# MLP stage with its input norm inside it, rings of three, and the sample tile's second product in column tiles

## Chip, cores and metric

The kernel runs on one core of a Trainium2 chip. The metric is device time in microseconds for one execution of the whole program: one decoder step of two layers over 1024 prompt tokens and 32 sample tokens. The change touches the MLP of each layer and the norms beside it.

## The reference, cut to what matters

`x` holds 1056 token rows of 1024 values (the prompt, then the 8 x 4 sample tokens). The MLP is the last part of each of two layers:

```
D_MODEL = 1024
D_FF = 4 * D_MODEL

def rmsnorm(x, g):
    x32 = x.astype(F32)
    y = x32 * lax.rsqrt(jnp.mean(x32 * x32, axis=-1, keepdims=True) + NORM_EPS) * g.astype(F32)
    return y.astype(x.dtype)

def sq_relu_mlp(xn, w1, w2):
    return jnp.square(jax.nn.relu(xn @ w1)) @ w2

for l in range(DEPTH):
    ...
        xp = xp + rmsnorm(sq_relu_mlp(rmsnorm(xp, g[4]), w_ff1[l], w_ff2[l]), g[5])
        xs = xs + rmsnorm(sq_relu_mlp(rmsnorm(xs, g[4]), w_ff1[l], w_ff2[l]), g[5])
```

## The kernel before

The program is a row of stages, one after the other. In a stage each engine (SP for the loads, PE, ACT, DVE) runs its own list of instructions in order; waits on semaphores tie them together. All of `x` stays on chip as nine token tiles: eight of 128 rows and one of 32, the sample tile.

Products are made with about the precision of fp32 from rounded operands: `times3` (L196 to L200) adds three matmuls, high by low, low by high and high by high. So each operand needs a high part (a cast to fp32r, made by ACT) and a low part (the difference, made by DVE).

`stage_norm_split` (L322) makes the normed input of the MLP. It scales each row tile on ACT (L360), transposes it in two halves on PE (L378), multiplies by the gain on DVE (L405), and splits it: ACT casts the high part `xh` (L347), DVE makes the low part `xl` (L389). It does that for all nine tiles; the sums of squares were left in `G.stat` by the stage before it.

`stage_mlp` (L412) then takes three groups of tokens: tiles 0 to 2, tiles 3 to 5 (384 tokens each), and tiles 6 to 8 (two full tiles and the sample tile, 288 tokens). Each group goes through all 4096 hidden units in 32 steps of 128. A step is:

- SP loads `w1b` and `w2b` (1 MB each), one pair for two steps (a chunk), into two alternating buffers (L453, L454). It waits until the low parts of the chunk before the last are made (`low1`, `low2`).
- ACT casts `w1h` (L522) and `w2h` (L529), DVE makes `w1l` (L575) and `w2l` (L579), in two slots each.
- PE's `up`: 8 x 3 matmuls of 384 (or 288) columns give the hidden tile, transposed, in a PSUM bank.
- ACT applies relu (L513); DVE squares (L562), casts `hh` (L566) and makes `hl` (L568), and raises `activated`.
- PE's `down`: for each of three token tiles and two halves of the output, 3 matmuls of 512 columns, which add up in PSUM over the 32 steps. The sample tile is treated like a full one.

PE issues `up` of step j + 1 before `down` of step j. At the end of a group the tails of its tiles follow: ACT sums squares and takes the root (L304, L307), DVE makes the reciprocal, y (L315) and adds it to x (L319). The first `down` of the next group waits for those adds. `stage_norm` (L130) of the next layer starts with squares of x on ACT (L153).

Steps are loops of eight (`Fori`), four rounds a group. The set-up of a group's end and of the next one's first step is written out.

## Time and profile before

| | |
|---|---|
| device time, three runs | 4331.84, 4341.72, 4342.35 us (median 4341.72) |
| span of the profiled execution | 4337.2 us |
| PE busy | 3653.4 us (84%) |
| DVE busy | 1919.7 us (44%) |
| ACT busy | 1329.1 us (31%) |
| mean granted TensorE clock | 0.881 |
| read from HBM | 323.06 MB |

All times in the views are microseconds from the start of the span, unless they say ns. The profiled execution's own time is its span; a run's time holds a little more than the span, so the median of the runs is compared with the span, not set equal to it. Matmuls are pipelined: the time from the start of one to the start of the next tells the pace, not the duration in the row. L198 to L200 are lines of the helper `times3`, so a row says by the tiles' names which product it is: `mlp_xl,s_mlp_w1h` belongs to `up`, `s_mlp_w2l,s_mlp_hh` to `down`. The granted clock (PEclk) is a share of TensorE's full rate. A row of a window gives its bounds and length, then the busy time (and the number of instructions) of PE, PE's weight loads, DVE, ACT and POOL, then the granted clock, the share of DMA time and GB/s. A row of the timeline gives start, duration, engine, line, operation, tiles, shapes and count, and in brackets the idle time before it and who ended it.

### The profile page before, as it was taken

Reading aid. Unit: us, or ns where it says so; the run is one execution under the profiler, and the core shown is the slowest. Engines: PE = TensorE matmul, PEld = TensorE weight load, DVE = VectorE, ACT = ScalarE, POOL = GpSimd, SP = SyncE. Lnnn points to the kernel's source line nnn. Section 1 sums busy time; section 2 is a strip of 40 time slices with the busy share of each in tenths; the row PEclk is TensorE's granted clock in tenths of the full one; section 3 lists DMA queues with packets and bytes.
Section 4 is the critical chain, followed back from the end, with each engine's and each line's share of the span. In section 5 each row is a group of like instructions: output and inputs, shape, how many; then the busy total and the mean of one; then the engine's idle time right before and its main releaser. Section 6 shows DMA issues by size and latency. Waiting matters only on the chain. (4 is left out here: it accounts for less than half of the span.)

```text
span 4337.2 us, 45172 instructions
## 1 busy us (share of the span) xinstructions
PE 3653.4 (84%) x17641; PEld 2941.7 (68%) x17641; DVE 1919.7 (44%) x3397; ACT 1329.1 (31%) x2116; POOL 122.3 (3%) x136
## 2 busy tenths in 40 slices
PE   6869926896788799999997998675868979999997
PEld 5734613435578699898885764563748869989887
DVE  3556997403232544445443310443523254444544
ACT  4342105432232422323334310211323242232332
POOL 0011200122000000000000000000000000000000
PEclk9989968998886799999998999555889679999999
DMA  2013100145130133333431100001122023333343
GB/s 79 16 45 82 27 1 1 51 134 175 49 102 30 53 128 131 114 123 117 143 129 39 44 20 21 1 4 38 44 68 88 25 102 117 136 117 116 127 145 118
DMA packets 223064, 336.08 MB, mean 77 GB/s; under 512 B 33205, under 2 KB 161821, under 8 KB 222882
## 3 DMA queue, kind: packets, MB, share of 16 engines
q1 hardware_dynamic: 211106, 291.63, 19.9%
q0 software_dynamic: 11776, 41.95, 3.0%
q8 instruction: 124, 2.03, 0.2%
q14 instruction: 58, 0.48, 0.0%
HBM read 323.06 MB, written 10.19 MB: 77 GB/s over the span
## 5 line engine op out<-in xcount | busy, mean ns | idle before, releaser
L198 PE MATMUL ps<-mlp_xl,s_mlp_w1h 128*128 128x384 f32 (+1 forms) x1536 | 504.1, 328 | 59.9 <-DVE s_mlp_w1l L575 59.9
L199 PE MATMUL ps<-mlp_xh,s_mlp_w1l 128*128 128x384 f32 (+1 forms) x1536 | 500.6, 326 | 0.0
L200 PE MATMUL ps<-mlp_xh,s_mlp_w1h 128*128 128x384 f32 (+1 forms) x1536 | 499.3, 325 | 0.0
L579 DVE TENSOR_TENSOR s_mlp_w2l<-s_mlp_w2b,s_mlp_w2h 128x1024 fp32r<-128x1024 f32 x192 | 235.3, 1225 | 536.2 <-ACT s_mlp_w2h L529 535.4
L199 PE MATMUL ps<-s_mlp_w2h,s_mlp_hl 128*128 128x512 f32 x1152 | 450.5, 391 | 0.0
L198 PE MATMUL ps<-s_mlp_w2l,s_mlp_hh 128*128 128x512 f32 x1152 | 449.5, 390 | 0.0
L200 PE MATMUL ps<-s_mlp_w2h,s_mlp_hh 128*128 128x512 f32 x1152 | 449.3, 390 | 0.0
L529 ACT CAST s_mlp_w2h<-s_mlp_w2b 128x1024 fp32r<-128x1024 f32 x192 | 201.4, 1049 | 598.6 <-PE ps L200 598.6
L198 PEld LDWEIGHTS ps<-mlp_xl,s_mlp_w1h 128*128 128x128 f32 x1536 | 292.9, 191 | 67.8 <-DVE s_mlp_w1l L575 61.3
L199 PEld LDWEIGHTS ps<-mlp_xh,s_mlp_w1l 128*128 128x128 f32 x1536 | 292.9, 191 | 6.5
L200 PEld LDWEIGHTS ps<-mlp_xh,s_mlp_w1h 128*128 128x128 f32 x1536 | 292.6, 190 | 0.0
L200 PEld LDWEIGHTS ps<-s_mlp_w2h,s_mlp_hh 128*128 128x128 f32 x1152 | 216.3, 188 | 46.5
L198 PEld LDWEIGHTS ps<-s_mlp_w2l,s_mlp_hh 128*128 128x128 f32 x1152 | 216.3, 188 | 40.8
L199 PEld LDWEIGHTS ps<-s_mlp_w2h,s_mlp_hl 128*128 128x128 f32 x1152 | 216.2, 188 | 39.7
L575 DVE TENSOR_TENSOR s_mlp_w1l<-s_mlp_w1b,s_mlp_w1h 128x1024 fp32r<-128x1024 f32 x192 | 233.9, 1218 | 19.2 <-ACT s_mlp_w1h L522 19.0
L513 ACT ACTIVATE s_mlp_relu<-ps 128x384 f32<-128x384 f32 (+1 forms) x192 | 89.3, 465 | 459.0 <-PE ps L200 459.0
L562 DVE TENSOR_TENSOR s_mlp_hf<-s_mlp_relu 128x384 f32<-128x384 f32 (+1 forms) x192 | 100.7, 525 | 244.5 <-ACT s_mlp_relu L513 239.9
L522 ACT CAST s_mlp_w1h<-s_mlp_w1b 128x1024 fp32r<-128x1024 f32 x192 | 200.6, 1045 | 22.2 <-DMA s_mlp_w2b<-w_ff 22.2
L954 PE MATMUL ps<-xnT,s_convsel_w 128*128 128x352 f32 x576 | 177.3, 465 | 1.3 <-DMA s_convsel_w<-w_in_even 1.3
L1065 DVE TENSOR_SCALAR_CACHE_REDUCE s_convsel_junk<-ev_mixT,s_convsel_mid 128x384 f32<-128x384 f32 (+2 forms) x192 | 168.8, 941 | 0.0
L954 PEld LDWEIGHTS ps<-xnT,s_convsel_w 128*128 128x128 f32 x576 | 108.4, 192 | 58.0 <-DMA s_convsel_w<-w_in_even 1.4
L198 PE MATMUL ps<-s_orows_wl,s_orows_sh 128*128 128x512 f32 x288 | 114.2, 396 | 11.3 <-DVE s_orows_wl L2197 8.3
(499 smaller groups left out, 6222.9 us busy)
## 6 DMA issues: line engine op xcount, KB each, us to landing
s_mlp_w1b<-w_ff SPq DMA_DIRECT2D x96, 1024.0 KB, 5.4
s_mlp_w2b<-w_ff SPq DMA_DIRECT2D x96, 1024.0 KB, 7.4
x_kb<-cache_mem_k SPq DMA_DIRECT2D x16, 512.0 KB, 7.2
x_vb<-cache_mem_v SPq DMA_DIRECT2D x2, 4096.0 KB, 21.1
s_orows_raw<-w_in_odd SPq DMA_DIRECT2D x32, 256.0 KB, 3.4
s_convsel_w<-w_in_even SPq DMA_DIRECT2D x12, 512.0 KB, 3.9
x<-x_prompt SPq DMA_DIRECT2D x1, 4096.0 KB, 12.8
ev_mixT<-w_in_even SPq DMA_DIRECT2D x16, 256.0 KB, 3.5
```

The source lines that it names most:

```text
L198: nc.tensor.matmul(out, ah, bl, start=first, stop=False, skip_group_check=True)
L199: nc.tensor.matmul(out, al, bh, start=False, stop=False, skip_group_check=True)
L200: return nc.tensor.matmul(out, ah, bh, start=False, stop=last, skip_group_check=True)
L513: nc.scalar.activation(relu[:, j % 2, 0:w], G.ps[:, 6 + j % 2, 0:w], ACT.Relu).then_inc(rectified, 1)
L522: nc.scalar.copy(w1h[:, j % 2], w1b[:, j // FC % 2, :, at]).then_inc(high1, 1)
L529: nc.scalar.copy(w2h[:, j % 2], w2b[:, j // FC % 2, j % FC, :]).then_inc(high2, 1)
L562: nc.vector.tensor_tensor(hf[:, 0:w], r, r, ALU.mult).then_inc(sq_done, 1)
L575: nc.vector.tensor_tensor(w1l[:, j % 2], w1b[:, j // FC % 2, :, at], w1h.bitcast(F32)[:, j % 2], ALU.subtract).then_inc(low1, 1)
L579: nc.vector.tensor_tensor(w2l[:, j % 2], w2b[:, j // FC % 2, j % FC, :], w2h.bitcast(F32)[:, j % 2], ALU.subtract).then_inc(low2, 1)
L954: ins = nc.tensor.matmul(G.ps[:, i % 6, 0:CW], w[:, q % 4, k, :], G.xnT[:, k, c * CW:(c + 1) * CW], start=(k == 0), stop=(k == KD - 1))
L1065: chain.add(nc.vector.tensor_scalar(dst[:, 0:wd], scores[:, OFF[t]:OFF[t] + wd], thr[:, j:j + 1], None, ALU.is_ge, ALU.add, accum_out=cnt[ ...
```

## The change

`stage_norm_split` is dropped; its work goes into `stage_mlp`, which takes `G.x` itself. The norm of group 0 is done at the head of the stage; that of groups 1 and 2 is spread over the steps of the group before (`turn_at`: from step 10 of a group on, one half tile each third step). `xh` and `xl` hold two groups instead of all tokens.

The loops are written out (96 steps). The split weights have three slots (`RING`); ACT and DVE make them two steps ahead of the products. The cast of the hidden tile moves from DVE to ACT (`round_hidden`), `hf_` has two slots.

In group 2 `down` covers the two full tiles. The sample tile's product is `down_sample`, once after each second step: four fp32 matmuls from the raw `w2b` and from `hf_`, each with 32 output rows in its own column tile (`tile_position`): two steps by two halves of the output, in one PSUM bank. They are added up in the sample tile's tail. SP gets a further wait, `sample_used`, before it reloads a chunk's buffers.

The first `down` of a group waits for `y_free` (the PSUM tile has been read) instead of `added`. After each tail ACT squares x anew (`square_x`), and the norm at the head of layer 1 takes these sums (`squares=(l == 0)`).

```diff
-def stage_norm_split(nc, G, name, src, rows, gain, hi, lo, squares=False, at=0):
...
-def stage_mlp(nc, G, name, xh, xl, w1, w2, gain):
...
+def stage_mlp(nc, G, name, gain_in, w1, w2, gain):
...
+    RING = 3
+    groups = [(3 * i, ROWS[3 * i:3 * i + 3]) for i in range(3)]
+    steps = [(g, j) for g in range(3) for j in range(NF)]
+    S_ALL = len(steps)
+    halves = [(t, hf) for t in range(NT + 1) for hf in range(2)]
+    turn_at = {NF * g + 10 + 3 * q: 6 * (g + 1) + q for g in range(2) for q in range(6)}
...
+        xh, xl = (S.sb(n, [P, 2, KD, 3 * P], F32R) for n in ("xh", "xl"))
+        w1b = S.sb("w1b", [P, 2, KD, FC * P])
+        w2b = S.sb("w2b", [P, 2, FC, D])
+        w1h, w1l = (S.sb(n, [P, RING, KD, P], F32R) for n in ("w1h", "w1l"))
+        w2h, w2l = (S.sb(n, [P, RING, D], F32R) for n in ("w2h", "w2l"))
+        hh, hl = (S.sb(n, [P, 2, 3 * P], F32R) for n in ("hh", "hl"))
+        hf_ = S.sb("hf", [P, 2, 3 * P])
+        relu = S.sb("relu", [P, 2, 3 * P])
...
+            sp.dma_start(gT[:], gain_in.rearrange("(k p) -> p k", p=P), allow_slow_non_contiguous=True).then_inc(gain_col_in, 16)
+            for c in range(S_ALL // FC):
+                if c >= 2:
+                    sp.wait_ge(low1, FC * (c - 1))
+                    sp.wait_ge(low2, FC * (c - 1))
+                if c - 2 >= 2 * NF // FC:
+                    sp.wait_ge(sample_used, c - 1 - 2 * NF // FC)
+                cc = c % (NF // FC)
+                sp.dma_start(w1b[:, c % 2], w1v[:, :, cc * FC * P:(cc + 1) * FC * P]).then_inc(chunk_in[c % 2], 16)
+                sp.dma_start(w2b[:, c % 2], w2v[:, cc * FC:(cc + 1) * FC, :]).then_inc(chunk_in[c % 2], 16)
+                if c == 1:
+                    sp.dma_start(gB[:], bc(gain.rearrange("(o n) -> o n", o=1), [P, D])).then_inc(gain_row_in, 16)
+            sp.wait_ge(gain_row_in, 16)
...
+            def turn(e, b):
+                t, hf = halves[e]
+                r = ROWS[t]
+                pe.wait_ge(row_scaled, t + 1)
+                for k in range(4):
+                    kk = 4 * hf + k
+                    ins = nc.tensor.transpose(G.ps[:, b, k * P:k * P + r], scaled[0:r, t % 2, kk * P:(kk + 1) * P],
+                                              G.ident[0:r, 0:r])
+                ins.then_inc(turned, 1)
+
+            def up(s):
+                g, j = steps[s]
+                w = width(g)
+                pe.wait_ge(low1, s + 1)
+                if j == 0:
+                    pe.wait_ge(x_low, 6 * (g + 1))
+                b = bank()
+                bank_uses.append((rectified, s + 1))
+                for k in range(KD):
+                    ins = times3(nc, G.ps[:, b, 0:w], w1h[:, s % RING, k, :], w1l[:, s % RING, k, :],
+                                 xh[:, g % 2, k, 0:w], xl[:, g % 2, k, 0:w], k == 0, k == KD - 1)
+                ins.then_inc(hidden, 1)
+
+            def down(s):
+                g, j = steps[s]
+                pe.wait_ge(low2, s + 1)
+                pe.wait_ge(activated, s + 1)
+                for i in range(3 if g < 2 else 2):
+                    if g and j == 0:
+                        pe.wait_ge(y_free, 3 * (g - 1) + i + 1)
+                    for n in range(2):
+                        tok, half = slice(i * P, (i + 1) * P), slice(n * 512, (n + 1) * 512)
+                        ins = times3(nc, G.ps[:, 2 * i + n, :], hh[:, s % 2, tok], hl[:, s % 2, tok],
+                                     w2h[:, s % RING, half], w2l[:, s % RING, half], j == 0, j == NF - 1)
+                ins.then_inc(used, 1)
+
+            def down_sample(s):
+                if s == 2 * NF + 1:
+                    pe.wait_ge(y_free, 6)
+                c = s // FC
+                for q in range(2):
+                    for n in range(2):
+                        o = 64 * q + 32 * n
+                        ins = nc.tensor.matmul(G.ps[o:o + NS, 4, :], hf_[:, (s - 1 + q) % 2, 2 * P:2 * P + NS],
+                                               w2b[:, c % 2, q, n * 512:(n + 1) * 512], start=(s == 2 * NF + 1),
+                                               stop=(s == S_ALL - 1), tile_position=(0, o))
+                ins.then_inc(sample_used, 1)
+
+            for e in range(6):
+                turn(e, e)
+            up(0)
+            for s in range(S_ALL):
+                if s + 1 < S_ALL:
+                    up(s + 1)
+                if s in turn_at:
+                    e = turn_at[s]
+                    b = bank()
+                    bank_uses.append((gained, e + 1))
+                    turn(e, b)
+                down(s)
+                if s >= 2 * NF and s % 2:
+                    down_sample(s)
...
+            def round_w1(s):
+                c = s // FC
+                act.wait_ge(chunk_in[c % 2], 32 * (c // 2 + 1))
+                if s >= RING:
+                    act.wait_ge(hidden, s - RING + 1)
+                nc.scalar.copy(w1h[:, s % RING], w1b[:, c % 2, :, (s % FC) * P:(s % FC + 1) * P]).then_inc(high1, 1)
+
+            def round_w2(s):
+                c = s // FC
+                if s >= RING:
+                    act.wait_ge(used, s - RING + 1)
+                nc.scalar.copy(w2h[:, s % RING], w2b[:, c % 2, s % FC, :]).then_inc(high2, 1)
...
+            def rectify(s):
+                w = width(steps[s][0])
+                act.wait_ge(hidden, s + 1)
+                if s >= 2:
+                    act.wait_ge(sq_done, s - 1)
+                b = hidden_bank(s)
+                nc.scalar.activation(relu[:, s % 2, 0:w], G.ps[:, b, 0:w], ACT.Relu).then_inc(rectified, 1)
+
+            def round_hidden(s):
+                w = width(steps[s][0])
+                act.wait_ge(sq_done, s + 1)
+                if s >= 2:
+                    act.wait_ge(used, s - 1)
+                nc.scalar.copy(hh[:, s % 2, 0:w], hf_[:, s % 2, 0:w]).then_inc(rounded, 1)
...
+            def tail(t):
+                if t >= 2:
+                    act.wait_ge(added, t - 1)
+                r = ROWS[t]
+                if t == NT:
+                    act.wait_ge(added, NT)
+                    nc.scalar.copy(y[0:r, 0, :].rearrange("p (a n) -> p a n", a=2)[:, 0, :], G.ps[64:64 + r, 4, :]).then_inc(s_moved, 1)
+                    nc.scalar.copy(y[0:r, 0, 512:1024], G.ps[96:96 + r, 4, :]).then_inc(s_moved, 1)
+                    nc.scalar.copy(y[0:r, 1, 512:1024], G.ps[32:32 + r, 4, :]).then_inc(s_moved, 1)
+                    act.wait_ge(s_summed, 2)
+                    nc.scalar.activation(junk[0:r, :], y[0:r, 0, :], ACT.Square, accum_out=st[0:r, t % 2, 0:1]).then_inc(squared, 1)
...
+            act.wait_ge(meaned, 1)
+            nc.scalar.activation(rs[:], stat, ACT.Sqrt).then_inc(rooted_in, 1)
+            round_w1(0)
+            act.wait_ge(inverted, 1)
+            scale(0)
+            scale(1)
+            round_x(0)
+            round_x(1)
+            scale(2)
+            round_x(2)
+            round_x(3)
+            round_w1(1)
+            round_x(4)
+            round_x(5)
+            round_w2(0)
+            round_w2(1)
+            for s in range(S_ALL):
+                g, j = steps[s]
+                if s + 2 < S_ALL:
+                    round_w1(s + 2)
+                rectify(s)
+                if j == 0 and g:
+                    round_hidden(s)
+                    act.wait_ge(used, NF * g)
+                    for i in range(3):
+                        tail(3 * (g - 1) + i)
+                    for i in range(3):
+                        square_x(3 * (g - 1) + i)
+                if s + 2 < S_ALL:
+                    round_w2(s + 2)
+                if not (j == 0 and g):
+                    round_hidden(s)
+                if s + 1 in turn_at and turn_at[s + 1] % 2 == 0:
+                    scale(halves[turn_at[s + 1]][0])
+                if s - 1 in turn_at:
+                    round_x(turn_at[s - 1])
+            act.wait_ge(used, S_ALL)
+            tail(6)
+            tail(7)
+            act.wait_ge(sample_used, NF // 2)
+            tail(8)
+            for t in range(6, 9):
+                square_x(t)
...
+            def square(s):
+                g, j = steps[s]
+                w = width(g)
+                dve.wait_ge(rectified, s + 1)
+                if s >= 2:
+                    dve.wait_ge(activated, s - 1)
+                if g == 2 and j >= 2:
+                    dve.wait_ge(sample_used, j // 2)
+                v = relu[:, s % 2, 0:w]
+                nc.vector.tensor_tensor(hf_[:, s % 2, 0:w], v, v, ALU.mult).then_inc(sq_done, 1)
+
+            def low_hidden(s):
+                w = width(steps[s][0])
+                dve.wait_ge(rounded, s + 1)
+                nc.vector.tensor_tensor(hl[:, s % 2, 0:w], hf_[:, s % 2, 0:w], hh.bitcast(F32)[:, s % 2, 0:w],
+                                        ALU.subtract).then_inc(activated, 1)
...
+            def tail(t):
+                r = ROWS[t]
+                if t == NT:
+                    dve.wait_ge(s_moved, 3)
+                    nc.vector.tensor_tensor(y[0:r, 0, 0:512], y[0:r, 0, 0:512], G.ps[0:r, 4, :], ALU.add).then_inc(s_summed, 1)
+                    nc.vector.tensor_tensor(y[0:r, 0, 512:1024], y[0:r, 0, 512:1024], y[0:r, 1, 512:1024], ALU.add).then_inc(s_summed, 1)
+                    dve.wait_ge(s_summed, 2)
+                dve.wait_ge(rooted, t + 1)
+                nc.vector.reciprocal(st[0:r, t % 2, 2:3], st[0:r, t % 2, 1:2]).then_inc(inv, 1)
+                dve.wait_ge(inv, t + 1)
+                yt = y[0:r, t % 2, :].rearrange("p (a n) -> p a n", a=2)
+                src = yt if t == NT else G.ps[0:r, 2 * (t % 3):2 * (t % 3) + 2, :]
+                nc.vector.scalar_tensor_tensor(out=yt, in0=src, scalar=st[0:r, t % 2, 2:3],
+                                               in1=gB[0:r, :].rearrange("p (a n) -> p a n", a=2),
+                                               op0=ALU.mult, op1=ALU.mult).then_inc(y_free, 1)
+                dve.wait_ge(y_free, t + 1)
+                nc.vector.tensor_tensor(G.x[0:r, t, :], G.x[0:r, t, :], y[0:r, t % 2, :], ALU.add).then_inc(added, 1)
...
+            nc.vector.tensor_scalar(stat, stat, 1.0 / D, EPS, ALU.mult, ALU.add).then_inc(meaned, 1)
+            dve.wait_ge(rooted_in, 1)
+            nc.vector.reciprocal(stat, rs[:]).then_inc(inverted, 1)
+            low_w1(0)
+            dve.wait_ge(gain_col_in, 16)
+            for e in range(6):
+                gain_x(e, e)
+                if e >= 1:
+                    low_x(e - 1)
+                if e == 4:
+                    low_w1(1)
+            low_x(5)
+            low_w2(0)
+            low_w2(1)
+            for s in range(S_ALL):
+                g, j = steps[s]
+                if s + 2 < S_ALL:
+                    low_w1(s + 2)
+                square(s)
+                if j == 0 and g:
+                    low_hidden(s)
+                    if g == 1:
+                        dve.wait_ge(gain_row_in, 16)
+                    for i in range(3):
+                        tail(3 * (g - 1) + i)
+                if s + 2 < S_ALL:
+                    low_w2(s + 2)
+                if not (j == 0 and g):
+                    low_hidden(s)
+                if s - 1 in turn_at:
+                    gain_x(turn_at[s - 1], turn_bank(s - 1))
+                    low_x(turn_at[s - 1])
+            for t in range(6, 9):
+                tail(t)
...
@@ -2791,13 +2871,10 @@
         g = d["norm_g"][l]
         with ExitStack() as ctx:
             G.xnT = ctx.enter_context(nc.sbuf_tensor(f"xnT{l}", [P, KD, TOK], F32))
-            stage_norm(nc, G, f"n{l}a", G.x, ROWS, g[0], G.xnT)
+            stage_norm(nc, G, f"n{l}a", G.x, ROWS, g[0], G.xnT, squares=(l == 0))
             (even_mixer if l == 0 else odd_mixer)(nc, G)
             cross(nc, G, l)
-        with ExitStack() as ctx:
-            xh, xl = (ctx.enter_context(nc.sbuf_tensor(f"mlp_{n}{l}", [P, KD, TOK], F32R)) for n in ("xh", "xl"))
-            stage_norm_split(nc, G, f"n{l}f", G.x, ROWS, g[4], xh, xl)
-            stage_mlp(nc, G, f"mlp{l}", xh, xl, d["w_ff1"][l], d["w_ff2"][l], g[5])
+        stage_mlp(nc, G, f"mlp{l}", g[4], d["w_ff1"][l], d["w_ff2"][l], g[5])
     stage_store(nc, G)
```

## Rows read from the trace of the kernel before

**Rows 1.** The page: its first line.

```profile
span 4337.2 us, 45172 instructions
```

**Rows 2.** Windows of groups 1 and 2 of layer 0.

```profile
1771.80:2046.90 275.10, 268.50 (x1345) 245.07 (x1344) 130.63 (x169) 83.21 (x105) 0.00 (x0) 0.99 0.36 123
2046.90:2290.40 243.50, 235.94 (x1345) 211.71 (x1344) 119.92 (x167) 78.76 (x103) 0.00 (x0) 0.99 0.35 121
```

**Rows 3.** Timeline of one step of a full group: start, duration, engine, line.

```profile
1951.70 1.05 ACT L529 CAST s_mlp_w2h<-s_mlp_w2b 128x1024 fp32r<-128x1024 f32 x1 [3.61 <-PE ps L200]
...
1952.65 1.04 ACT L522 CAST s_mlp_w1h<-s_mlp_w1b 128x1024 fp32r<-128x1024 f32 x1
...
1952.85 1.23 DVE L579 TENSOR_TENSOR s_mlp_w2l<-s_mlp_w2b,s_mlp_w2h 128x1024 fp32r<-128x1024 f32 x1 [3.19 <-ACT s_mlp_w2h L529]
...
1953.99 1.22 DVE L575 TENSOR_TENSOR s_mlp_w1l<-s_mlp_w1b,s_mlp_w1h 128x1024 fp32r<-128x1024 f32 x1
...
1960.01 1.05 ACT L529 CAST s_mlp_w2h<-s_mlp_w2b 128x1024 fp32r<-128x1024 f32 x1 [3.61 <-PE ps L200]
```

**Rows 4.** Timeline of steps of group 2, PE and DVE.

```profile
2062.73 0.40 PE L198 MATMUL ps<-s_mlp_w2l,s_mlp_hh 128*128 128x512 f32 x1
...
2066.85 0.29 PE L198 MATMUL ps<-mlp_xl,s_mlp_w1h 128*128 128x288 f32 x1
...
2070.05 0.40 PE L198 MATMUL ps<-s_mlp_w2l,s_mlp_hh 128*128 128x512 f32 x1
...
2071.59 0.46 DVE L568 TENSOR_TENSOR s_mlp_hl<-s_mlp_hf,s_mlp_hh 128x288 fp32r<-128x288 f32 x1
```

**Rows 5.** DMA issues: count, KB each, us to landing.

```profile
s_mlp_w1b<-w_ff SPq DMA_DIRECT2D x96, 1024.0 KB, 5.4
s_mlp_w2b<-w_ff SPq DMA_DIRECT2D x96, 1024.0 KB, 7.4
```

**Rows 6.** Timeline of the norm and the stage's start, layer 0.

```profile
1464.69 2.19 ACT L360 ACTIVATE s_n0f_scaled<-x,stat 128x1024 f32<-128x1024 f32 x2 [0.28 <-DVE stat L396]
...
1475.47 0.68 DVE L389 TENSOR_TENSOR mlp_xl<-s_n0f_full,mlp_xh 128x512 fp32r<-128x512 f32 x1
...
1491.38 0.43 SPq L453 DMA_DIRECT2D s_mlp_w1b<-w_ff  x1
...
1501.48 1.04 ACT L522 CAST s_mlp_w1h<-s_mlp_w1b 128x1024 fp32r<-128x1024 f32 x1 [11.08 <-DMA s_mlp_w2b<-w_ff]
...
1503.91 0.69 PE L198 MATMUL ps<-mlp_xl,s_mlp_w1h 128*128 128x384 f32 x1 [15.80 <-DVE s_mlp_w1l L575]
```

**Rows 7.** Timeline of both group boundaries: DVE's first tail, PE's restarts.

```profile
1773.78 1.28 DVE L315 SCALAR_TENSOR_TENSOR s_mlp_y<-ps,st,s_mlp_g 128x1024 f32<-128x1024 f32 x1
...
1782.80 0.69 PE L198 MATMUL ps<-mlp_xl,s_mlp_w1h 128*128 128x384 f32 x1 [6.60 <-DVE s_mlp_w1l L575]
...
2057.85 0.61 PE L198 MATMUL ps<-mlp_xl,s_mlp_w1h 128*128 128x288 f32 x1 [7.56 <-DVE s_mlp_w1l L575]
```

**Rows 8.** A window behind the first restart, and timeline where matmuls shorten again.

```profile
1782.80:1786.00 3.20, 3.20 (x10) 3.20 (x11) 3.10 (x5) 0.00 (x0) 0.00 (x0) 0.50 0.03 5
...
1788.38 0.34 PE L200 MATMUL ps<-mlp_xh,s_mlp_w1h 128*128 128x384 f32 x1
...
2061.53 0.29 PE L198 MATMUL ps<-mlp_xl,s_mlp_w1h 128*128 128x288 f32 x1
```

**Rows 9.** Timeline of PE in the attention stage: column tiles (128*32) and transposes.

```profile
874.90 1.90 PE L1562 MATMUL ps<-s_sattend_kT,s_sattend_qb 128*32 128x512 f32 x4
...
876.73 1.09 PE L1539 MATMUL ps<-ident,xnT 128*128 128x128 f32 x8
...
982.13 1.95 PE L1611 MATMUL ps<-xnT,s_sattend_pT 128*32 128x128 f32 x64 [0.44 <-DMA xnT<-cache_v,run]
```

**Rows 10.** Timeline of DVE at the end of layer 0.

```profile
2298.95 1.21 DVE L319 TENSOR_TENSOR x<-x,s_mlp_y 32x1024 f32<-32x1024 f32 x1
...
2311.09 0.17 DVE L182 TENSOR_SCALAR stat<-stat 128x9 f32<-128x9 f32 x1 [10.93 <-ACT s_n1a_junk L153]
```

More of the change, by code:

```diff
@@ L412, in stage_mlp @@
[L412 to L438 removed]
+        st = G.st
@@ new lines, in stage_mlp @@
+        stat = G.stat[:, 0:NT + 1]
+        gain_row_in, gain_col_in = S.sem("gain_row_in"), S.sem("gain_col_in")
+        chunk_in = [S.sem(f"chunk_in{i}") for i in range(2)]
+        high1, low1, high2, low2, hidden, rectified, sq_done, rounded, activated, used, sample_used = (
+            S.sem(s) for s in ("high1", "low1", "high2", "low2", "hidden", "rectified", "sq_done", "rounded", "activated",
+                               "used", "sample_used"))
+        meaned, rooted_in, inverted, row_scaled, turned, gained, x_high, x_low = (
+            S.sem(s) for s in ("meaned", "rooted_in", "inverted", "row_scaled", "turned", "gained", "x_high", "x_low"))
@@ L439, in stage_mlp @@
+        squared, rooted, inv, y_free, added, x_squared, s_moved, s_summed, cleared = (
+            S.sem(s) for s in ("squared", "rooted", "inv", "y_free", "added", "x_squared", "s_moved", "s_summed", "cleared"))
         w1v = w1.rearrange("(k p) n -> p k n", p=P)
@@ L441, in stage_mlp, with width @@
         block = S.open()
+        def width(g):
+            return sum(groups[g][1])
         @block.sync
         def _(sp):
[L445 to L454 removed]
@@ new lines, in scale, with round_x @@
+            def scale(t):
+                r = ROWS[t]
+                if t >= 2:
+                    act.wait_ge(turned, 2 * (t - 1))
+                nc.scalar.activation(scaled[0:r, t % 2, :], G.x[0:r, t, :], ACT.Copy, scale=stat[0:r, t:t + 1]).then_inc(row_scaled, 1)
+            def round_x(e):
+                t, hf = halves[e]
+                r, g, i = ROWS[t], t // 3, t % 3
+                act.wait_ge(gained, e + 1)
+                if e == 12:
+                    act.wait_ge(hidden, NF)
+                nc.scalar.copy(xh[:, g % 2, 4 * hf:4 * hf + 4, i * P:i * P + r], full[:, e % 2, :, 0:r]).then_inc(x_high, 1)
@@ new lines, in square_x @@
+            def square_x(t):
+                r = ROWS[t]
+                act.wait_ge(added, t + 1)
+                nc.scalar.activation(junk[0:r, :], G.x[0:r, t, :], ACT.Square, accum_out=G.stat[0:r, t:t + 1]).then_inc(x_squared, 1)
+                act.wait_ge(x_squared, t + 1)
+            act.wait_ge(meaned, 1)
[4 more added lines that the diff above has]
+            scale(1)
```

263 lines of the change are left out of this document (50 added, 213 removed).

## The prediction

> **What bounds the kernel now.** I read the page first: one span of 4337.2 us [rows 1], with PE the busiest engine. The two MLP stages are its largest part, so the second view was the windows over the token groups of layer 0. Group 1 takes 275.1 us and group 2 takes 243.5 us; in both PE is busy for all but some 7 us [rows 2]. A busy PE proves little, so the third view was the timeline of single steps. One step of a full group lasts 8.31 us, from one cast of w2 to the next [rows 3], and the matmuls follow each other without a gap. In group 2 `down` takes 4.12 us and the narrower `up` 3.20 us [rows 4]. TensorE sets the pace of the steps; ACT, DVE and the weight loads stand idle beside it. What is not paced by TensorE is the start of the stage [rows 6] and each group boundary, where PE waits 6.60 us for a weight residual that DVE makes after its tails [rows 7].
>
> I write T for the moment at which PE starts the instruction after the last matmul of a `down` or of a sample product.
>
> **The change, part by part.**
>
> *Start of the stage.* Before, the norm of all nine tiles runs first, then the weights are loaded and split; the first matmul comes at 1503.91 [rows 6]. After, the loads go out when the norm would have begun, at about 1464.3. ACT asks for chunk 0 before it scales the first tile, and chunk 0 was usable 10.1 us after its first issue (1491.38 to 1501.48), so ACT casts at 1474.4 and scales at 1475.35. The sixth residual half ended 11.46 us after the first scale began (1464.69 to 1475.47 plus 0.68); one residual of w1 (1.14) now stands among them. First matmul: 1474.4 + 0.95 + 11.46 + 1.14 = 1488.0, a gain of **15.9 us** per layer. The wait for chunk 0 is why it is not more.
>
> *Transposes moved.* Twelve half-tile transposes now lie on PE's path, six in each of groups 0 and 1. Eight transposes last 1.09 us [rows 9], so four cost about 0.5: **+3.0 us** in each group. The scales, casts and residuals that go with them fall into idle time of ACT and DVE.
>
> *Boundary into group 1.* Before, it costs 275.1 - 32 x 8.31 = 9.2 us. After, the first tile's y is ready at T + 3.26 (1773.78 + 1.28), behind `up` (4.2), but each next tile takes DVE 2.64 more (in the last group the three adds end 9.76 after the last `down`, the first at about 4.5), so `down` waits 0.4 + 1.3 us. The last add ends at T + 9.8; ACT squares x of the third tile behind it (until T + 11.0) and only then casts w2 (1.05). DVE goes on with a w2 residual, a w1 residual, a square, a w2 residual and the hidden residual, until T + 16.6. PE has nothing after T + 14.1: 2.5 more. That is 4.2 instead of 9.2; with the transposes **-2.0 us**.
>
> *The sample product.* A step of group 2 gives up 6 of 18 matmuls: `down` falls from 4.12 to 2.75. Every second step, four fp32 products of 512 columns are added, in four column tiles. An fp32 product is two instructions. In the attention stage 64 instructions of 128 columns in four tiles last 1.95 us together, and four of 512 columns in one tile last 1.90 [rows 9]: four times the columns in the same time, so the tiles overlap. The eight instructions of a sample product, half of those 8192 columns, then cost about 1.05 us with the change of shape, and 3.7 if they ran one after the other. By this alone two steps would fall from 14.64 to 2 x (3.20 + 2.75) + 1.05 = 12.95 us. A rule speaks against it: by the Trainium skill, page TensorEngine Tiling (Array Packing), Key Properties, a change of the tiling mode drains TensorE. The four instructions in one tile stand between transposes of the whole array; the next transpose starts 1.83 us after them, 0.07 before their modelled end [rows 9], so a drain is small and already in my 1.05. A drain of 0.2 at each end would add 0.4 a pair, 13 us in all.
>
> *The wait that comes with it.* The sample product reads `w2b`, the raw chunk, after the second `down` of the chunk's pair. SP therefore waits for `sample_used` before it reloads that buffer. In groups 0 and 1 a chunk is requested some three steps before its use. In group 2, chunk c is requested when the product of step 2c-3 ends, and ACT wants it at the head of its round 2c-2, the very next one. Behind that wait in ACT's queue stand `rectify`, the w2 cast and `round_hidden` of this round, so DVE's `activated` and PE's next `down` wait too. From T, the end of a sample product:
> - about 0.35 until SP issues (the end of the last matmul and a semaphore's way, my estimate), 0.5 from the w1 load to the w2 load, 7.4 until w2 lands [rows 5]: ACT starts at T + 8.3 (A);
> - DVE's w1 residual starts at A + 1.15 and its next instruction 1.14 later [rows 3]; square 0.37, w2 residual 1.14, hidden residual 0.46 [rows 4]: `down` starts at A + 4.3 = T + 12.6;
> - meanwhile PE has one `up`, 3.20. It idles for 9.4 us;
> - then `down` 2.75, `up` 3.20, `down` 2.75, sample product 1.05. The second `down` does not wait: its hidden residual comes 2.95 after the first, `up` takes 3.20;
> - the clock: after 6.6 and 7.6 us of idleness PE came back with a granted clock of 0.50, the lower of its two levels (1.2 GHz instead of 2.4), once for 5.6 us (1782.80 to 1788.38) and once for 3.7 (2057.85 to 2061.53) [rows 7, 8]. Half of that is lost: 1.8 to 2.8, I take 2.2.
>
> A pair costs 12.6 + 9.75 + 2.2 = 24.5 us instead of 14.64. Chunks 34 to 47 wait so, 14 pairs. Group 2: boundary and first pair 22.4 (`down` of two tiles ends at T + 7.3, `up` at 10.5, the hidden residual comes at 16.4 as in group 1; then 2.75, 1.05 and a restart at 2.2), 14 x 24.5 = 343, last two steps 8.7 to the end of the last `down`; together 374.2 against 243.5: **+130.7 us**.
>
> By the Trainium skill, page DMA: Bandwidth & Descriptors, Anatomy of one DMA, a transfer costs 2.0 us plus its bytes over 436 GB/s; as an estimate for the two loads together 6.8 us. The rows give 7.9; by the page the total would be some 30 us lower, and still far above before.
>
> *End of the stage.* Before, the last x is done 9.76 us after the last `down` (2290.4 to 2298.95 + 1.21) [rows 2, 10]. After, the sample tile needs three copies, two adds and its square, one behind the other and behind tile 7's add, then the last square of x: about 15.6. In layer 0 the next norm then needs no squares and its first DVE step comes at T + 16.1 instead of T + 20.7 (2311.09) [rows 10]: **-4.6**; in layer 1 nothing is given back: **+5.9**.
>
> *Loops unrolled, rings of three.* Nothing: PE shows no gap at a loop's turn, and steady steps wait for no ring. The removed copies of hidden (DVE) and the memsets were hidden behind matmuls.
>
> Sum: 2 x (-15.9 + 3.0 - 2.0 + 130.7) - 4.6 + 5.9 = +233 us. Against the profiled span of 4337.2 that is 4570; the median of the runs, 4341.7, lies 4.5 above the span, so I forecast **4575 us**.
>
> **The rivals.**
> - *The load is hidden, and the change is faster.* If the chunk were there when ACT asks, a pair would cost 12.95 and group 2 22.4 + 14 x 12.95 + 8.7 = 212.4: total 2 x (-15.9 + 3.0 - 2.0 - 31.0) + 1.3 = -90, **4251 us**. For it: three slots in each ring and 5.4 us landings of w1. Against it: the rings hold split weights, not raw ones, and ACT's queue is in order. It decides only if the request came 9.4 us earlier than I read; for no loss 8.3 of the 11.6 us that a pair loses (24.5 - 12.95) would have to go, since 233 / 28 = 8.3. Chance 0.05.
> - *The column tiles run one after the other.* A product costs 3.7 instead of 1.05, 32 times: +85, **4660 us**. For it: at 512 columns each of the four streams is four times as long as in the row. Against it: the row of 64. Chance 0.06.
> - *The clock stays up in the stalls.* 30 restarts at 2.2 us less: **4509 us**. For it: the bursts in between are dense. Against it: both restarts of the rows. Chance 0.08.
> - *As forecast*, with the load late in each pair and the clock falling: 0.81.
>
> **How the numbers follow.** The likeliest case has bounds of its own: restart loss 1.8 to 2.8 (-12 to +18), landing 0.5 us either way in 28 loads (14 each way), boundaries and start 10. That is 4545 to 4612. To hold the time 8 times in 10, with the clock and the tile case partly in, I give **4525 to 4615**. About 0.3% (13 us) is what a measurement of this kernel can tell from no change. Faster 0.05 (the first rival), slower 0.94, within 0.3% 0.01 (the load partly hidden, at the one point where gain and loss cancel).
>
> **What would show it.** In the profile after: first matmul of the stage near 16 us earlier after the norm's start; boundary gaps of at most some 3 us into group 1; in group 2 fourteen PE gaps of about 9 us per layer, each before a `down` and ended by the hidden residual; ACT's w1 cast idle before it, ended by the DMA of `w2b`; SP's queue waiting for PE; mean clock near 0.8 in group 2; sample products of about 1 us. The forecast is wrong if ACT's cast of chunk 34 and later finds its data there, if the next landing takes far from 7.4 us when nothing else is in flight, or if a `down` can start without the blocked ACT round.

## The result and the profile after

The changed kernel takes **4579.61 us** (median of four runs, 4574.75 to 4587.35), the kernel before 4339.14 (four runs, 4331.84 to 4342.35). The ratio is 1.056, with a 95% interval of 1.0543 to 1.0575. The forecast was 4575, range 4525 to 4615.

The page of the changed kernel: its first line, two rows of the costliest groups of instructions, and the two weight loads.

```profile
span 4573.1 us, 44414 instructions
...
L198 PE MATMUL ps<-s_mlp_w2l,s_mlp_hh 128*128 128x512 f32 x1024 | 430.8, 421 | 288.3 <-DVE s_mlp_hl L619 284.0
...
L462 ACT CAST s_mlp_w1h<-s_mlp_w1b 128x1024 fp32r<-128x1024 f32 x192 | 200.8, 1046 | 416.7 <-DMA s_mlp_w2b<-w_ff 416.7
...
s_mlp_w1b<-w_ff SPq DMA_DIRECT2D x96, 1024.0 KB, 5.9
s_mlp_w2b<-w_ff SPq DMA_DIRECT2D x96, 1024.0 KB, 8.1
```

The span grew by 235.9 us (4337.2 in [rows 1]). The first `down` matmuls waited 288.3 us, nearly all for the hidden residual (L619 makes `hl`). That alone would send a reader to DVE. The other row corrects it: ACT's cast of w1 waited 416.7 us for the load of `w2b`, where the kernel before has 22.2:

```profile
L522 ACT CAST s_mlp_w1h<-s_mlp_w1b 128x1024 fp32r<-128x1024 f32 x192 | 200.6, 1045 | 22.2 <-DMA s_mlp_w2b<-w_ff 22.2
```

PE hides part of that wait behind an `up`, so its own is shorter.

The view of waits of the changed kernel (engine and line waited for, us in total, times, longest): PE and ACT over the whole program, and then SP's DMA queue from 1460 to 2430 us, which is layer 0's stage.

```profile
ACT s_mlp_w1h L462 <- DMA s_mlp_w2b<-w_ff: 416.7, 30, 15.7
...
PE ps L198 <- DVE s_mlp_hl L619: 284.0, 32, 9.8
```

```profile
SPq L374 <- PE ps L435: 350.4, 14, 42.7
```

There are 14 waits of SP in layer 0, for PE's sample product (L435), and L374 is the new `sample_used` wait. 30 waits of ACT are 14 in each layer and one at each start.

The windows of the changed kernel over groups 1 and 2 of layer 0, and within one pair of group 2 the stall, the restart and what follows (columns as in [rows 2]):

```profile
1754.00:2026.00 272.00, 268.50 (x1369) 242.99 (x1368) 122.17 (x149) 105.84 (x152) 0.00 (x0) 1.00 0.35 119
2026.00:2404.00 378.00, 237.59 (x1249) 193.77 (x1248) 101.03 (x130) 87.79 (x136) 0.00 (x0) 0.79 0.23 78
```

```profile
2101.80:2111.40 9.60, 0.00 (x0) 0.03 (x1) 3.24 (x5) 3.90 (x6) 0.00 (x0) 0.64 0.46 171
2111.40:2115.10 3.70, 3.70 (x10) 2.95 (x11) 1.39 (x2) 0.07 (x1) 0.00 (x0) 0.55 0.00 0
2115.10:2126.20 11.10, 11.10 (x72) 9.12 (x70) 1.59 (x2) 1.38 (x2) 0.00 (x0) 1.00 0.17 43
```

Group 1 takes 272.0 us instead of 275.1, group 2 takes 378.0 instead of 243.5 [rows 2]. PE's busy time in group 2 is about what it was, though a third of the `down` matmuls are gone; in the kernel with a third buffer below, with the same matmuls and without the stalls, it is 30.9 us less (206.69), or 2.2 for each of 14 restarts. It is the 14 stalls of 9.4 to 9.8 us that are new, each with a restart at about half the clock behind it. Such a pair, one in each engine's timeline (the changed kernel; bracket: idle before, and who ended it):

```profile
2097.36 1.06 PE L435 MATMUL ps<-s_mlp_w2b,s_mlp_hf 128*32 128x512 f32 x8
2098.35 0.40 PE L198 MATMUL ps<-s_mlp_xl,s_mlp_w1h 128*128 128x288 f32 x1
...
2098.54 0.37 SPq L376 DMA_DIRECT2D s_mlp_w1b<-w_ff  x1
2098.95 0.58 SPq L377 DMA_DIRECT2D s_mlp_w2b<-w_ff  x1
...
2107.08 1.04 ACT L462 CAST s_mlp_w1h<-s_mlp_w1b 128x1024 fp32r<-128x1024 f32 x1 [14.15 <-DMA s_mlp_w2b<-w_ff]
...
2108.16 1.22 DVE L576 TENSOR_TENSOR s_mlp_w1l<-s_mlp_w1b,s_mlp_w1h 128x1024 fp32r<-128x1024 f32 x1 [13.93 <-ACT s_mlp_w1h L462]
2109.30 0.45 DVE L614 TENSOR_TENSOR s_mlp_hf<-s_mlp_relu 128x288 f32<-128x288 f32 x1
2109.67 1.22 DVE L582 TENSOR_TENSOR s_mlp_w2l<-s_mlp_w2b,s_mlp_w2h 128x1024 fp32r<-128x1024 f32 x1
2110.81 0.45 DVE L619 TENSOR_TENSOR s_mlp_hl<-s_mlp_hf,s_mlp_hh 128x288 fp32r<-128x288 f32 x1
...
2111.40 0.77 PE L198 MATMUL ps<-s_mlp_w2l,s_mlp_hh 128*128 128x512 f32 x1 [9.62 <-DVE s_mlp_hl L619]
```

Read it from the top. The sample product ends, T = 2098.35. SP asks for the next chunk at T + 0.2 and T + 0.6. The chunk is usable at T + 8.7. DVE then needs four operations, and `down` starts 4.3 us after ACT. PE had one `up` to do in the meantime.

The start of the stage in layer 0 of the changed kernel, against [rows 6], and the end, against [rows 10]:

```profile
1457.81 0.17 DVE L640 TENSOR_SCALAR stat<-stat 128x9 f32<-128x9 f32 x1 [1.70 <-PEq L74]
...
1458.18 0.58 SPq L376 DMA_DIRECT2D s_mlp_w1b<-w_ff  x1
...
1466.84 1.04 ACT L462 CAST s_mlp_w1h<-s_mlp_w1b 128x1024 fp32r<-128x1024 f32 x1 [8.61 <-DMA s_mlp_w2b<-w_ff]
1467.79 2.18 ACT L474 ACTIVATE s_mlp_scaled<-x,stat 128x1024 f32<-128x1024 f32 x2
...
1479.72 0.66 PE L198 MATMUL ps<-s_mlp_xl,s_mlp_w1h 128*128 128x384 f32 x1 [5.19 <-DVE s_mlp_xl L600]
...
2411.17 0.58 ACT L508 COPY s_mlp_y<-ps 32x512 f32<-32x512 f32 x1 [4.21 <-DVE x L638]
...
2417.37 1.21 DVE L638 TENSOR_TENSOR x<-x,s_mlp_y 32x1024 f32<-32x1024 f32 x1
...
2420.29 0.17 DVE L182 TENSOR_SCALAR stat<-stat 128x9 f32<-128x9 f32 x1 [1.71 <-PEq L74]
```

The whole difference, segment by segment. A segment ends with the start of a group's first `up` or the end of its last `down`; values are after minus before, in us:

| segment | layer 0 | layer 1 | forecast |
|---|---|---|---|
| norm's first DVE step to first `up` | -18.0 | -18.1 | -15.9 |
| group 0 | +6.4 | +7.2 | +3.0 |
| group 1 | -3.1 | -1.4 | -2.0 |
| group 2 | +134.5 | +133.8 | +130.7 |
| end of the stage | -4.4 | +6.2 | -4.6 / +5.9 |
| sum | +115.4 | +127.7 | +111.2 / +121.7 |

The two sums make +243.1; the span grew by 235.9, so the rest of the program was 7.2 us shorter in this execution. Most of that lies ahead of the first edited instruction (the table starts at 1457.81; in the kernel before it starts at 1463.98). In two kernels below, which have the same code up to there, the same first load is issued at 1464.73 and 1466.28, where it is at 1458.18 here: it is spread between executions, not the change.

### The profile page after: what moved, and what is told of

The parts are those of the page before. It is cut to its first block and busy times, and to the rows that moved or that the text cites. A ratio compares the mean times of both kernels' runs of the same rounds, so it can differ in the third digit from the quotient of the medians.

```text
span 4573.1 us, 44414 instructions
## 1 busy us (share of the span) xinstructions
PE 3644.1 (80%) x17513; PEld 2890.7 (63%) x17513; DVE 1832.3 (40%) x3199; ACT 1413.9 (31%) x2332; POOL 122.0 (3%) x136
## 3 DMA queue, kind: packets, MB, share of 16 engines
q1 hardware_dynamic: 211106, 291.63, 19.3%
q8 instruction: 140, 2.29, 0.2%
## 5 line engine op out<-in xcount | busy, mean ns | idle before, releaser
L198 PE MATMUL ps<-s_mlp_w2l,s_mlp_hh 128*128 128x512 f32 x1024 | 430.8, 421 | 288.3 <-DVE s_mlp_hl L619 284.0
L198 PE MATMUL ps<-s_mlp_xl,s_mlp_w1h 128*128 128x384 f32 (+1 forms) x1536 | 500.4, 326 | 9.5 <-DVE s_mlp_xl L600 9.5
L200 PE MATMUL ps<-s_mlp_xh,s_mlp_w1h 128*128 128x384 f32 (+1 forms) x1536 | 496.4, 323 | 0.0
L199 PE MATMUL ps<-s_mlp_xh,s_mlp_w1l 128*128 128x384 f32 (+1 forms) x1536 | 496.1, 323 | 0.0
L199 PE MATMUL ps<-s_mlp_w2h,s_mlp_hl 128*128 128x512 f32 x1024 | 422.4, 413 | 0.0
L200 PE MATMUL ps<-s_mlp_w2h,s_mlp_hh 128*128 128x512 f32 x1024 | 421.8, 412 | 0.0
L462 ACT CAST s_mlp_w1h<-s_mlp_w1b 128x1024 fp32r<-128x1024 f32 x192 | 200.8, 1046 | 416.7 <-DMA s_mlp_w2b<-w_ff 416.7
L198 PEld LDWEIGHTS ps<-s_mlp_xl,s_mlp_w1h 128*128 128x128 f32 x1536 | 291.5, 190 | 41.9 <-issue 35.2
L199 PEld LDWEIGHTS ps<-s_mlp_xh,s_mlp_w1l 128*128 128x128 f32 x1536 | 290.9, 189 | 6.7
L200 PEld LDWEIGHTS ps<-s_mlp_xh,s_mlp_w1h 128*128 128x128 f32 x1536 | 290.4, 189 | 0.0
L200 PEld LDWEIGHTS ps<-s_mlp_w2h,s_mlp_hh 128*128 128x128 f32 x1024 | 205.2, 200 | 46.8
```

Source lines behind the costliest of these rows:

```text
L198: nc.tensor.matmul(out, ah, bl, start=first, stop=False, skip_group_check=True)
L199: nc.tensor.matmul(out, al, bh, start=False, stop=False, skip_group_check=True)
L200: return nc.tensor.matmul(out, ah, bh, start=False, stop=last, skip_group_check=True)
L462: nc.scalar.copy(w1h[:, s % RING], w1b[:, c % 2, :, (s % FC) * P:(s % FC + 1) * P]).then_inc(high1, 1)
```

## The experiments

Each of the seven kernels was edited from the changed kernel. The ratios are to the kernel before, which ran beside them (medians 4339.93 us for four of them and 4340.45 for the three others, of seven runs each). "Load late" means that the request for a chunk waits for the sample product.

### A third buffer for w2 in group 2

The theory says that the loss is the late request. So the request must come a pair earlier, with the sample product left as it is. `scaled` is free once the last tile is transposed, and its 8 KB a partition hold one chunk of w2.

```diff
+        w2bufs = [w2b[:, 0], w2b[:, 1], scaled[:]]
+
+        def w2buf(c):
+            return w2bufs[(c - NF) % 3 if c >= NF else c % 2]
...
-                if c - 2 >= 2 * NF // FC:
-                    sp.wait_ge(sample_used, c - 1 - 2 * NF // FC)
+                if c == NF + 2:
+                    sp.wait_ge(turned, 2 * NT + 2)
+                if c >= NF + 3:
+                    sp.wait_ge(sample_used, c - 2 - NF)
...
-                sp.dma_start(w2b[:, c % 2], w2v[:, cc * FC:(cc + 1) * FC, :]).then_inc(chunk_in[c % 2], 16)
+                sp.dma_start(w2buf(c), w2v[:, cc * FC:(cc + 1) * FC, :]).then_inc(chunk_in[c % 2], 16)
...
```

> The changed kernel with a third place for the raw w2 chunk in group 2 (the tile `scaled`, idle by then): SP then waits for the sample product of the chunk before the last instead of the last one. My theory (the load is requested too late, and ACT's queue stands behind it): the fourteen gaps of 9.6 us per layer go, a pair of steps falls from 24.8 to about 12.95 us, group 2 from 378 to about 212, the whole to about 4248 us (4230 to 4270). Rival A (the column tiles, or the changes of tile shape, are what costs): the sample products are still there, and the time stays above 4500. Rival B (only the clock is at fault and PE would be slow anyway): group 2 stays above 330 us.

Measured: **4254.61 us**, ratio to before 0.9808 (0.9791 to 0.9824), within what was expected. One buffer is worth 325 us against the changed kernel. Windows of this kernel: group 2 of layer 0, and 100 us within it.

```profile
2035.55:2248.96 213.41, 206.69 (x1249) 172.43 (x1247) 103.60 (x130) 90.95 (x136) 0.00 (x0) 0.98 0.40 134
2100.00:2200.00 100.00, 100.00 (x611) 83.97 (x609) 48.42 (x61) 42.31 (x61) 0.00 (x0) 1.00 0.49 165
```

The stalls are gone: PE is busy for 100.00 of 100.00 us at a clock of 1.00, and the pairs follow each other every 13.03 us (the prediction's first rival worked out 12.95). Everything else of the change is still in this kernel, and it is 1.9% faster than before: the wait costs more than the whole 5.6%. That settles the main point.

### The sample tile as before, and the late load alone

Two kernels take the product in column tiles away again: `down` has all three tiles in group 2, and the sample tile's tail reads PSUM as the others do. The first drops the `sample_used` wait with it. The second keeps a wait at the same place, on `down` of the same step.

```diff
-                if c - 2 >= 2 * NF // FC:
-                    sp.wait_ge(sample_used, c - 1 - 2 * NF // FC)
...
-                for i in range(3 if g < 2 else 2):
+                for i in range(3):
...
-                if s >= 2 * NF and s % 2:
-                    down_sample(s)
...
```

```diff
                 if c - 2 >= 2 * NF // FC:
-                    sp.wait_ge(sample_used, c - 1 - 2 * NF // FC)
+                    sp.wait_ge(used, 2 * (c - 1))
```

> The changed kernel with one part undone: the sample tile goes through `down` as a full tile, there is no sample product and SP has no wait for it. My theory: steps of group 2 take 7.32 us as before the change, group 2 about 237, the end of each stage some 5 us less, the whole about 4288 us (4270 to 4305): below the kernel before by the parts that remain (start, boundaries, the squares). Rival (rings, unrolled code or the norm inside cost the time): above 4400.

> The kernel with the sample tile as a full tile and no column tiles, but in group 2 SP waits before it reloads a chunk's buffers until the second `down` of the chunk before is done: the late request alone. My theory: the gaps come back without any column tile, about 9.6 us each, a pair costs 12.8 + 4.12 + 3.2 + 4.12 + 2.2 = 26.4 us, group 2 about 400, the whole about 4615 us (4580 to 4650). Rival A (column tiles or changes of shape): about 4288, like the kernel with the full tile and no wait.

Measured: **4291.21 us** without the wait (ratio 0.9886, 0.9870 to 0.9903) and **4642.70 us** with it (ratio 1.0701, 1.0683 to 1.0719), both within what was expected. The wait does it by itself, with no column tile in the kernel: +351.5 us, or 12.6 for each of 28 pairs. With the four kernels so far the two parts can be read apart:

| | load early | load late |
|---|---|---|
| sample tile as a full one | 4291.21 | 4642.70 |
| in column tiles | 4254.61 | 4579.61 |

The column tiles are worth 36.6 us with the load early and 63.1 with it late; the late load costs 351.5 or 325.0.

### The late load with less behind it

Where does the stall come from: from the load itself, or from what stands behind it in ACT's queue? Two kernels keep the late request. One puts ACT's and DVE's work on the hidden tile ahead of the round's weights, so that `down` no longer waits for the load:

```diff
                 g, j = steps[s]
+                early = g == 2 and j
+                if early:
+                    rectify(s)
+                    round_hidden(s)
                 if s + 2 < S_ALL:
                     round_w1(s + 2)
-                rectify(s)
+                if not early:
+                    rectify(s)
...
```

The other has SP wait only before the w2 load, which is the only one that the sample product reads, and gives w2 semaphores of its own, so that ACT's cast of w1 doesn't wait for w2:

```diff
                 sp.dma_start(w1b[:, c % 2], w1v[:, :, cc * FC * P:(cc + 1) * FC * P]).then_inc(chunk_in[c % 2], 16)
-                sp.dma_start(w2b[:, c % 2], w2v[:, cc * FC:(cc + 1) * FC, :]).then_inc(chunk_in[c % 2], 16)
+                if c - 2 >= 2 * NF // FC:
+                    sp.wait_ge(sample_used, c - 1 - 2 * NF // FC)
+                sp.dma_start(w2b[:, c % 2], w2v[:, cc * FC:(cc + 1) * FC, :]).then_inc(chunk2_in[c % 2], 16)
...
```

> The changed kernel with another order in the rounds of group 2 alone: ACT does rectify and round_hidden before the weight casts, DVE square and the hidden residual before the weight residuals. The late request stays. My theory (half of the gap is that `down` stands behind a load it doesn't need): `down` starts at once, and PE waits only for the w1 residual before the next `up`: a gap of about 4.9 us instead of 9.6, a pair 17.9 us, or 20.1 if the clock still falls; the whole 4387 to 4448 us. Rival (the load alone bounds the pair, whatever stands behind it): the gap stays near 9 us, 4560 to 4590. If the request were no matter at all, about 4248.

> The changed kernel, but SP issues the w1 load before it waits for the sample product, and the w2 load after it, each with a semaphore of its own. My theory: only w2 is late, 1 MB instead of 2 behind the request, landing about 5.4 us after its issue; ACT's w2 cast starts at T + 5.8, `down` at T + 8.6, the gap is about 5.4 us, a pair 18.4 us, or 20.5 with the slow restart; the whole 4400 to 4460 us. Rival (a fixed delay per request sets the gap, not the bytes): the gap stays above 8 us and the whole above 4530.

Measured: **4463.85 us** (ratio 1.0287, 1.0270 to 1.0305), above what was expected, and **4455.86 us** (ratio 1.0268, 1.0251 to 1.0285), within it. Timeline of each: what the load released, then PE's stall. First the kernel with the hidden tile ahead, then the one with w1 not held.

```profile
2127.06 1.04 ACT L462 CAST s_mlp_w1h<-s_mlp_w1b 128x1024 fp32r<-128x1024 f32 x1 [7.38 <-DMA s_mlp_w2b<-w_ff]
...
2129.41 0.61 PE L198 MATMUL ps<-s_mlp_xl,s_mlp_w1h 128*128 128x288 f32 x1 [4.72 <-DVE s_mlp_w1l L581]
```

```profile
2130.43 0.37 SPq L378 DMA_DIRECT2D s_mlp_w2b<-w_ff  x1
2130.89 0.41 SPq L375 DMA_DIRECT2D s_mlp_w1b<-w_ff  x1
...
2135.68 1.04 ACT L470 CAST s_mlp_w2h<-s_mlp_w2b 128x1024 fp32r<-128x1024 f32 x1 [8.63 <-DMA s_mlp_w2b<-w_ff]
...
2138.50 0.77 PE L198 MATMUL ps<-s_mlp_w2l,s_mlp_hh 128*128 128x512 f32 x1 [4.77 <-DVE s_mlp_hl L621]
```

Both halve the stall, in different ways. With the hidden tile ahead, PE has a `down` more to do before it needs the chunk, so now `up` waits for the residual of w1. With w1 not held, the w2 load goes first and is usable 5.25 us after its issue, where it took 8.1 behind a w1. It is not alone on its way: the w1 load in the rows is that of the next chunk, which SP issues right behind it. So still 2 MB go out with the request; what changed is their order, and that the w1 of the chunk itself landed a pair of steps earlier.

The mean stall in layer 0 is 9.5 us in the changed kernel, 5.1 and 5.0 in these two; a pair takes 24.8, 20.5 and 20.3 us. So the order of ACT's queue made about half of the stall. The pair fell by the 4.3 to 4.5 us by which the stall fell, and by nothing more: the clock loss did not shrink with it. 20.5 - 13.03 - 5.1 = 2.4 us are lost in the restart after a stall of 5 us, 2.2 after one of 9.5. The first kernel missed its expectation by 16 us on the high side, and the upper end (4448) already had a restart of 2.2 in a pair of 20.1: the stall was 5.1 instead of 4.9 and the restart 2.4, which makes some 11 of the 16; the rest is open.

### The late load with PE kept busy

The third part of a pair's loss is the clock. Here PE gets 40 matmuls of 512 columns in each pair, issued ahead of the waiting `down`; they write to a PSUM bank that nothing reads. The stall as a delay stays.

```diff
+                if s > 2 * NF + 1 and s % 2 == 0 and s < S_ALL - 2:
+                    for m in range(40):
+                        nc.tensor.matmul(G.ps[:, 5, :], w1h[:, (s + 1) % RING, 0, :],
+                                         w2h[:, s % RING, 0:512], start=True, stop=True, skip_group_check=True)
```

> The changed kernel with forty matmuls of 512 columns more in each of the fourteen gaps per layer, into a bank that nobody reads: about 9.1 us of work in a gap of 9.6, so that PE doesn't stand still. It computes the same result. If the slow restart costs 2.2 us a pair, as I took it, the pairs fall by that and the whole to about 4518 us (4500 to 4535). If the clock has no part, 4580. If the load is only hidden behind an idle PE and the added matmuls come on top, above 4800.

Measured: **4524.80 us**, ratio 1.0421 (1.0403 to 1.0438), within what was expected. The window over four pairs of this kernel:

```profile
2063.38:2150.00 86.62, 86.62 (x471) 71.63 (x472) 22.62 (x29) 19.58 (x30) 0.00 (x0) 1.00 0.28 98
```

The clock stays at 1.00, and 54.8 us are won by doing more work: 54.8 / 28 = 2.0 us a pair, against the 2.2 that the prediction put down for a restart. The load is as late as it was: from the end of a sample product to the next `down` it is 13.0 us on the mean in both kernels. The sample product still comes only every 22.2 us in the first pairs, and up to 24.1 later, so the late load itself keeps its price.

### The best of it

The third buffer, together with three repairs at the places where the change left PE waiting: ACT scales the tiles before it asks for chunk 0; the squares of x come after the boundary's round instead of inside it; the sample tile's copies run as soon as its product is done, into `scaled`, beside tile 7's tail.

```diff
             nc.scalar.activation(rs[:], stat, ACT.Sqrt).then_inc(rooted_in, 1)
-            round_w1(0)
             act.wait_ge(inverted, 1)
...
-                    for i in range(3):
-                        square_x(3 * (g - 1) + i)
...
+                if g and 1 <= j <= 3:
+                    square_x(3 * (g - 1) + j - 1)
             act.wait_ge(used, S_ALL)
             tail(6)
-            tail(7)
             act.wait_ge(sample_used, NF // 2)
+            nc.scalar.copy(scaled[0:NS, 0, 0:512], G.ps[64:64 + NS, 4, :]).then_inc(s_moved, 1)
+            nc.scalar.copy(scaled[0:NS, 0, 512:1024], G.ps[96:96 + NS, 4, :]).then_inc(s_moved, 1)
+            nc.scalar.copy(scaled[0:NS, 1, 512:1024], G.ps[32:32 + NS, 4, :]).then_inc(s_moved, 1)
+            tail(7)
...
```

> The third place for w2, and three more edits: at the head of the stage ACT casts w1 of chunk 0 after the scales and not before them; after a boundary ACT squares x in the three steps that follow and not before the next w2 cast; at the end the sample tile's halves are copied to a tile of their own right after its product, not behind tile 7's add. Expected against the kernel with the third place alone: start 8 us less per layer, boundaries 2.3 and 8 (5.8 idle, 2.2 slow clock), end 4.5: about 4203 us (4190 to 4220). If the start is bound by the landing of chunk 0 and not by ACT's order, only 3 of the 8 come.

Measured: **4217.67 us** (4214.88 to 4229.30), ratio 0.9724 (0.9706 to 0.9741): 2.8% faster than before, where the change as made is 5.6% slower, and within what was expected. The start of the stage in layer 0 of this kernel:

```profile
1464.73 0.58 SPq L383 DMA_DIRECT2D s_mlp_w1b<-w_ff  x1
...
1465.06 2.19 ACT L481 ACTIVATE s_mlp_scaled<-x,stat 128x1024 f32<-128x1024 f32 x2 [0.28 <-DVE stat L643]
...
1473.72 1.04 ACT L469 CAST s_mlp_w1h<-s_mlp_w1b 128x1024 fp32r<-128x1024 f32 x1
...
1477.01 0.66 PE L198 MATMUL ps<-s_mlp_xl,s_mlp_w1h 128*128 128x384 f32 x1 [4.33 <-DVE s_mlp_xl L606]
```

From the first load's issue to the first matmul it is 12.3 us, where the changed kernel has 21.5: chunk 0 lands behind the scaling, and its cast waits for nothing. Against the kernel with only the third buffer, the segments of both layers together give: start -19.3, groups 0 and 1 -7.3, group 2 -3.2, end -7.4, sum -37.2; the medians differ by 36.9. The parts came out otherwise than expected: the start gave 9.7 us a layer for 8, the end 3.7 for 4.5, and the two boundaries 5.3 for 10.3. PE no longer waits for the hidden residual at the boundary into group 1, but at the one into group 2 it still waits 3.33 us, and the granted clock stood at 0.50 for 6.1 us behind that.

## Why the prediction was right

- **The wait and its price.** "SP waits for `sample_used`", and behind it ACT's round, DVE's `activated` and PE's `down`: each link is in the timeline, and the kernels above took the links out one at a time. `down` at T + 12.6 was forecast; it came at T + 13.05 (2098.35 to 2111.40). The request was earlier than I put it (w2 at T + 0.6, forecast 0.85), the landing slower (8.1 against 7.4, the largest error of the term; the kernel with the third buffer, whose request is not late, has 8.2 in its profile, so the late request is not the reason; what is stays open), ACT to `down` 4.3 as forecast. The 9.4 us of idleness were 9.5.
- **The clock.** 2.2 us a restart: 24.78 a pair, less 13.03 for the pair without a stall and 9.54 for the stall, is 2.2; by PE's busy time it is 2.2, by the filled kernel 2.0.
- **Group 2 as a whole.** 14 pairs of 24.78 instead of 24.5 make +3.9 us in each layer, and that is what the segment is above the forecast (+3.8 and +3.1).
- **The column tiles.** A product was to cost 1.05; it is 1.13 (13.03 less twice 2.75 + 3.20), and the eight instructions show 1.06. The serial case (3.7) is out. The page TensorEngine Tiling (Array Packing) of the Trainium skill (Key Properties) has the engine drain at a change of the tiling mode. The trace does not contradict it, but puts it at about a tenth of a microsecond each way: the product starts 0.32 after the start of the matmul ahead, where the pace is 0.23, and the matmul behind it takes 0.24 instead of 0.13.
- **The boundaries.** 0.4 + 1.3 us and 2.5 us of waits were forecast; 1.01 and 2.29 were measured. Those 2.29 are one `down` waiting for the hidden residual.
- **The start.** -15.9 was forecast and it is -18.0. The term was mis-sized: the 10.1 us until chunk 0 is usable, taken from before [rows 6], were 8.7 here (1458.18 to 1466.84).
- **The end.** -4.6 and +5.9 against -4.4 and +6.2.
- **The term that was wrong:** "Twelve half-tile transposes ... +3.0 us in each group." For group 1 that was so. Group 0 grew by 6.4 and 7.2. What I left out is that `up(s + 1)` now runs across the group boundary: the first `up` of group 1 (4.2 us) is issued ahead of the last `down` of group 0, so it lies in group 0. With it and six transposes of 0.45, group 0 is +6.9. My group 2 rightly had 31 `up`s, since its first lies in group 1; but groups 0 and 1 had 32 each where 64 and one of group 2's have to go. So one `up` of 3.2 us was missing from each layer.
- **How it added up.** Measured less forecast, both layers: start -4.3, group 0 +7.6, group 1 -0.5, group 2 +6.9, end +0.5, together +10.2; the 7.2 us that the rest of the program was shorter took most of it back. The hit within 5 us is in part luck; an error of 10 would still have been inside the range. The bounds of the likeliest case were added up wrongly: 12 or 18, 14 and 10 make 4539 to 4617, not 4545 to 4612. The measured time lies inside either.
- **The estimate from a page.** The page DMA: Bandwidth & Descriptors of the Trainium skill (Anatomy of one DMA) gives its formula for transfers that GpSimd issues; SP issues these, so the 6.8 us for the two loads was carried over from another path. Measured are 8.5 from the first issue to ACT (2098.54 to 2107.08), and the rows of before (7.9) were the better guide.

The rivals: the first (load hidden, 4251) needed the request 9.4 us earlier; the third buffer gives a whole pair more, and 4254.61. The second and third are ruled out by 1.13 us a product and by the 0.55 in the window behind a stall.

## What to carry to other kernels

When a consumer of a buffer is moved later, price the request for the next load from that new moment, and follow everything that stands behind the load's first reader in an in-order queue: here a saving of 1.6 us a pair cost 11.8. A stall named after a small DVE operation was a missing buffer three engines away; here the row that waits for a load named it, with 22.2 us before and 416.7 after. And test an expensive wait by giving it a buffer before touching the arithmetic around it: everything else in this change was good for 2%, and 2.8 with its order mended.
